# Order of the PEER token product and the next token's row spreading on TensorE

**Profiler page.** The page is one execution under the profiler, slowest core; times in us unless marked ns, Lnnn a source line. Parts: engine busy times, 40 slices in busy tenths (PEclk is TensorE's granted clock), DMA queues, the critical chain, the costliest instruction groups (busy, mean ns, idle before and its releaser), DMA issues. The chain is left out here.

```text
span 4232.1 us, 44119 instructions
## 1 busy us (share of the span) xinstructions
PE 3398.7 (80%) x14424; PEld 1900.0 (45%) x14424; DVE 1753.4 (41%) x3866; ACT 604.2 (14%) x1535; POOL 872.3 (21%) x934
## 2 busy tenths in 40 slices
PE   8989999999998999999999964666665566665564
PEld 6757777777766777777766640000000000000000
DVE  1376555655552000000001795444444544444444
ACT  1001222222221000000001111111111111111111
POOL 1000222112120000000000223333333333333332
PEclk9989999999998799999999985555555555555555
DMA  4332333322323433333333218999999999999997
GB/s 178 130 136 100 104 113 103 113 97 98 113 77 105 139 119 119 122 125 119 120 118 120 104 69 326 417 416 418 417 418 416 415 416 415 411 417 417 408 418 310
DMA packets 185063, 973.34 MB, mean 230 GB/s; under 512 B 25264, under 2 KB 67120, under 8 KB 71728
## 3 DMA queue, kind: packets, MB, share of 16 engines
q0 software_dynamic: 92160, 671.13, 38.5%
q1 hardware_dynamic: 85744, 278.57, 19.3%
q10 hardware_dynamic: 7104, 23.01, 1.4%
HBM read 940.20 MB, written 32.44 MB: 230 GB/s over the span
## 5 line engine op out<-in xcount | busy, mean ns | idle before, releaser
L1460 DVE CUSTOM_DVE_ANT_0 ring<-ring,psum 128x1024 f32<-128x1024 f32 x640 | 755.8, 1218 | 874.8 <-DMA ring<-in_peer_u,idx 869.8
L732 PE MATMUL psum<-hT,selb 24*128 24x512 bf16 x1280 | 386.0, 602 | 630.6 <-DVE dots L1460 626.1
L440 PE MATMUL psum<-hT,ring 128*128 128x320 f32 x2752 | 765.5, 439 | 28.5 <-DMA ring<-in_w_glu 21.7
L732 PEld LDWEIGHTS psum<-hT,selb 24*128 24x128 bf16 x1280 | 65.3, 99 | 1352.8 <-DVE dots L1460 1342.3
L440 PEld LDWEIGHTS psum<-hT,ring 128*128 128x128 f32 x2752 | 528.4, 193 | 254.3 <-DMA ring<-in_w_glu 23.9
L494 PE MATMUL psum<-hT,ring 128*128 128x320 f32 x2112 | 627.2, 436 | 9.6 <-DMA ring<-in_w_att 8.0
L747 PE MATMUL psum<-ring,wz 128*8 128x512 f32 x2560 | 605.3, 1039 | 32.8 <-ACT wz L985 16.2
L494 PEld LDWEIGHTS psum<-hT,ring 128*128 128x128 f32 x2112 | 382.8, 192 | 143.2 <-issue 15.9
L1573 POOL DMA_INDIRECT ring<-in_peer_v,idx x320 | 299.6, 936 | 549.0 <-PE psum L747 522.9
L1570 POOL DMA_INDIRECT ring<-in_peer_u,idx x320 | 303.6, 949 | 473.8 <-DVE dots L1460 468.0
L1346 DVE SCALAR_TENSOR_TENSOR ring<-ring,psum 128x320 f32<-128x320 f32 x48 | 23.4, 488 | 650.9 <-PE psum L440 520.4
(11 more groups left out here) (315 smaller groups left out, 2768.1 us busy)
## 6 DMA issues: line engine op xcount, KB each, us to landing
ring<-in_w_merge SPq DMA_DIRECT2D x80, 1024.0 KB, 4.8
ring<-in_w_head SPq DMA_DIRECT2D x64, 1024.0 KB, 5.0
ring<-in_w_att SPq DMA_DIRECT2D x24, 1024.0 KB, 4.8
ring<-in_w_mem SPq DMA_DIRECT2D x16, 1024.0 KB, 4.7
ring<-in_w_glu SPq DMA_DIRECT2D x16, 1024.0 KB, 5.7
ring<-in_w_outp SPq DMA_DIRECT2D x16, 1024.0 KB, 4.8
ring<-in_w_pq SPq DMA_DIRECT2D x16, 1024.0 KB, 4.8
out_qkv_out<-ring ACTq DMA_DIRECT2D x16, 520.5 KB
```

Source lines behind the costliest of these rows:

```text
L440: last = mat(ps[bank][:, 0:n], ring[:, j, (k0 + kt) * P:(k0 + kt + 1) * P], src[:, kt, 0:n], start=kt == 0, stop=kt == kts - 1)
L732: last = mat(ps[q][:, :], selb[32 * q:32 * q + 24, j, :], hb[32 * q:32 * q + 24, g_, :], start=True, stop=True)
L1460: v.tensor_tensor_reduce(out=u, in0=u, in1=x, scale=1.0, scalar=0.0, op0=ALU.mult, op1=ALU.add, accum_out=dots[:, g_, j, half_:half_ + 1]) ...
```

**Starting point.**

| what | value |
| --- | --- |
| median of 3 runs (lowest to highest) | 4232.32 us (4230.63 to 4236.21) |
| profiled execution, its own time | 4233.94 us |
| its span in the profile | 4232.1 us |
| PE busy | 3398.7 us, 80% of the span |
| DVE busy | 1753.4 us, 41% |
| ACT busy | 604.2 us, 14% |
| POOL busy | 872.3 us, 21% |
| queue of the indirect DMAs | 671.13 MB, 38.5% of 16 DMA engines' span |

**Task.**

```python
u = expert_u[eidx]                                        # 128 rows for a token
act = jax.nn.gelu(jnp.einsum('td,thkd->thk', xblk, u))    # 128 dot products
v = expert_v[eidx]
return jnp.einsum('thk,thkd->td', gate * act, v)          # weighted sum of 128 rows
```

**Change tried.** The four lines that spread the next token's row stand behind the four matmuls of the token's product, in place of ahead of its waits. Nothing else differs.

```diff
             def pair(i, final=False):
                 for r in range(2 * group):
                     s, g_ = r % 4, r // group
-                    if r < 2 * group - 1:
-                        spread_token(i, r + 1)
-                    elif not final:
-                        spread_token(i + 1, 0)
                     pe.wait_ge(w_ready, 16 * i + r + 1)
                     pe.wait_ge(v_in[s], 64 * i + 16 * (r // 4) + 16)
                     if r % group == 0:
                         pe.wait_ge(acc_read[g_], i)
                     for q in range(4):
                         last = mat(psum[32 * q:32 * q + group, 4 + g_, :], wz[:, g_, r % group, :], ring[:, 4 + s, q * 512:(q + 1) * 512],
                                    start=r % group == 0, stop=r % group == group - 1, skip_group_check=True)
                     last.then_inc(summed, 1)
+                    if r < 2 * group - 1:
+                        spread_token(i, r + 1)
+                    elif not final:
+                        spread_token(i + 1, 0)
```

**Forecast.** The prediction took transfers to bound the kernel before and a loop over four engines to bound it after: 4232 + 163 (loop excess) + 10 (block ends) = 4405 us, range 4375 to 4445 us.

**After the run.** The kernel now needs 3.7% more time.

The changed kernel takes 4389.06 us (median; 4386.88 to 4389.48) against 4232.26 us before: a ratio of 1.0368, 95% interval 1.035 to 1.0386, 156.8 us slower. The profiled execution took 4389.48 us, its span is 4387.6 us.

What follows compares the result with a forecast made beforehand.

Steps and rivals of the forecast that it cites:

- The transfers set the pace before: Expert stage before the change: DMA share 1.01 at 414 GB/s, 2.1 MB a token, about 5.05 us; VectorE waits 3.55 us.
- The round is 5.56 us: Dot products to product 3.08 us, product through spreading to VectorE's next start 2.48 us: together 5.56 us a token.
- The work at loop ends stays off the loop: Expert stage: work at loop ends adds nothing to the loop, as each of these engines is idle for most of a period.
- The two periods don't add, since the rows are there ahead of their use: Expert stage: with four slots to each table, rows should arrive ahead of use, so loop and DMA periods don't add.
- 0.51 us a token, 163 us: Expert stage: the loop exceeds the DMA period by 0.51 us a token, over 320 tokens 163 us.
- Some 10 us for the ends of two blocks of 128 tokens: VectorE's roughly 8 us finishing each block of 128 tokens can't be made up by waiting transfers: some 10 us for both.
- The clock could rise and undo it: TensorE's granted clock rises from 0.50 to full, loop 4.3 us, time stays 4232 us; held unlikely, within 0.2% chance 0.03.
- The storing by ScalarE and GpSimd's issue stay off the loop: Expert stage: ScalarE's storing and GpSimd's issue add nothing to the loop, as each engine is idle most of a period.

**Why the prediction was right.**

The main cause of the 156.8 us is a round of four steps on three engines (TensorE's spreading, VectorE's dot products, ScalarE's weight, TensorE's product) that the new order closes, and that is longer than the transfers' period. TensorE runs its program in order. With the spreading for the next token behind the product of this one, it waits for the product, the product for ScalarE's weight, the weight for VectorE's dot products, and these for the spreading before. Outside the ends of blocks a token takes 5.59 us in the mean, where the transfers had set 5.12 us. The number that shows it: with the first half of the spreading put back ahead of the product, which takes 1.14 us out of the round, the kernel took 4232.65 us, 0.9999 of the time before.

- **"The transfers set the pace before."** Right. In the kernel before, VectorE waited 864.7 us for `peer_u` in the stage and 4.9 us for TensorE. With half of the bytes of `peer_v` left unfetched, the kernel before went from 4232 to 3851 us.
- **"The round is 5.56 us."** Right: 3.08 us from the first dot product to the product and 2.48 us from there to the next dot product had been read at two places of the trace before, where such a product and such a spreading happened to follow one another; afterwards most tokens took 5.55 or 5.56 us, and the mean outside the ends of blocks is 5.59 us. The next point says where the difference comes from. The prediction speaks of four engines; the four steps run on three, since two of them are TensorE's.
- **"The work at loop ends stays off the loop."** Not quite. The first of each eight tokens took about 5.75 us and the fifth about 5.63 us, some 10 us over the stage, but none of the last 16 tokens did, which stand outside TensorE's loop in the program. So the extra time comes with the looped code; what in it takes the time stays open.
- **"The two periods don't add, since the rows are there ahead of their use."** Right: VectorE waited for the transfers once in the changed kernel, 7.3 us at the start. An indirect DMA of `peer_u` landed 6.0 us after its issue, in place of 17.2 us.
- **"0.51 us a token, 163 us."** The mechanism was right, the size a little large. From the first token's dot product to the last one's, 319 tokens on, 1639.96 us passed before (2566.07 to 4206.03) and 1796.79 us after (2564.74 to 4361.53), 156.8 us more; the whole difference lies in this stage. Outside the ends of blocks a token took 5.12 us before, not 5.05. By the rate that the prediction names, 2.1 MB at 414 GB/s are 5.07 us, and of that rate one to two per cent carries other data of the stage. The round was 5.59 us in the mean, not 5.56. So the gap was 0.47 us, and 320 x 0.47 = 150 us.
- **"Some 10 us for the ends of two blocks of 128 tokens."** About 7 us; the prediction gives no working for its 10. In both kernels the token over which VectorE finishes a block takes 10.6 us. Before, at the first block, the next two came after 2.28 and 4.69 us, as their rows lay ready, which gave part back; after, the next came after 6.97 us. The four tokens from the 10.6 us on took 23.5 us before (at both blocks) and 28.7 and 29.0 us after. That is 10.7 us more, of which 8 x 0.47 = 3.8 us are already in the term above.
- **"The clock could rise and undo it."** It didn't: 0.50 granted in both, while TensorE's busy share of the stage fell from 60% to 43%.
- **"The storing by ScalarE and GpSimd's issue stay off the loop."** Right. The storing, in the second token of each eight, sits behind the weight, and those tokens took 5.55 us like most others; GpSimd's issue is early enough, as VectorE waited for transfers once. What stands between dot product and weight is on it. A copy of one column put there, 0.23 us, cost 78 us in the changed kernel and nothing in the kernel before (ratio 0.9998, 0.9989 to 1.0008).

That the transfers had become slower by themselves was the strongest other reading: the DMA engines' share was 0.99, and a token's bytes at 379 GB/s fill 5.53 of the 5.55 us. It fell with one number: with half of the bytes of `peer_v` left unfetched, the changed kernel still took 4389.97 us. The rate was the result of the pace, not its cause.

**What to carry to other kernels.**

When two independent jobs share an in-order engine, and the one that starts the next unit of work could run early, it belongs ahead of the one that waits for the end of this unit's chain. Otherwise the two chains run one behind the other; here four slots to each table did not prevent that. To price such a swap, add up the durations from start to start once round the new circle and compare with the present period: only the excess costs, and a circle shortened below that period costs nothing. Add what the ends of loops and blocks do, and take the periods as means over many units: here 5.59 and 5.12 us, where single rows and a rate had given 5.56 and 5.05. A part need not be moved whole: here half of the spreading kept ahead of the product was as good as all of it.

**What the runs showed of the hardware.**

The DMA share did not tell a full queue from one that follows. These are the median times from issue to landing of the two indirect DMAs in the stage (issues counted, us), first before, then after (there up to 4300 us; over the whole run the median for `peer_u` is 6.1 us):

```profile
ring<-in_peer_u,idx POOLq DMA_INDIRECT x320, 17.2
ring<-in_peer_v,idx POOLq DMA_INDIRECT x320, 16.9
```

```profile
ring<-in_peer_u,idx POOLq DMA_INDIRECT x312, 6.0
ring<-in_peer_v,idx POOLq DMA_INDIRECT x311, 6.3
```

At 414 GB/s the share was 1.01, at 379 still 0.99, with the extra copy 0.98 at 364, and only with half rows 0.82 at 286. By part 3 of the pages the same 92160 packets took 38.5% of 16 engines' span of 4232.1 us before and 39.7% of 4387.6 us after, which is 0.283 and 0.302 us a packet. The time to landing, 17 us against 6, did tell them apart. An estimate from these numbers says what it shows: a request was issued every 2.56 us before and every 2.8 us after, so between six and seven were under way at a time before, and about two after. With half of the bytes of `peer_v` the landing of `peer_u` took 12.0 us in the old order, where VectorE still waited for it, and 5.7 us in the new one.

The Trainium skill, page Perfetto Trace Analysis, section Identifying the Most-Contended Engine, says not to judge the DMA by occupancy, as 16 engines make that misleading, but by the utilization of the memory's bandwidth. The first half agrees with 0.99 at a rate 8 per cent below the former one. For the second, that page's section Engine Utilization gives 358 GB/s a core as 100%, and says that on trn2 a single core can pull more when only it is active, up to about 120%. By that the kernel before stood at 116% (414 GB/s), close to the ceiling, and the changed one at 106% (379 GB/s), below it, which fits that only the first was bound by transfers. With half of the bytes of `peer_v` the old order was still bound by them at 113% (406 GB/s), so the figure alone draws no sharp line between the two.
